# The mixer's closing LayerNorm and the router with tokens on partitions, the affine step and the modulation on the gathered rows

## The chip, the cores and the metric

The kernel runs on one core of a Trainium2 chip. The metric is the device time of one execution in microseconds (us), lower is better; a second number is the span that the profiler shows, from the first to the last instruction. The engines are TensorE (PE, with its weight loads as PEld), VectorE (DVE), ScalarE (ACT), GpSimd (POOL) and SyncE (SP), which issues nearly all DMAs, in its program's order, on one queue.

## The reference

Batch 1, 256 tokens (T), width D = 1024. Two layers of a hybrid block (convolution, retention, windowed attention) come first and are not touched. Then one layer of a second block:

```
mod = silu(c) @ w_ada + b_ada                    # sh1, sc1, gt1, sh2, sc2, gt2
x   = layer_norm(x, ln0_g, ln0_b)                # and ctx likewise
mo  = token_mixer(x * (1 + sc1) + sh1, ...)      # a recurrence over two directions, and a Fourier mix; closed by w_out
x   = layer_norm(alpha * x + gt1 * mo, ln1_g, ln1_b)
h   = x * (1 + sc2) + sh2
f   = moe_ffn(h)
out = layer_norm(alpha * x + gt2 * f, ln2_g, ln2_b)

def layer_norm(u, g, b):
    mean = u.mean(-1); var = ((u - mean) ** 2).mean(-1)
    return (u - mean) * rsqrt(var + 1e-5) * g + b

def moe_ffn(h):                                  # 32 experts, 4 of them for each token
    logits = h @ w_router + b_router
    top_val, top_idx = top_k(logits, 4); gates = softmax(top_val)
    # for each expert e and each of its tokens:
    u = h[token] @ w1[e] + b1[e]                 # 1024 -> 2048, glu and lin interleaved
    y = clamped_swiglu(u) @ w2[e] + b2[e]        # 1024 -> 1024
    out[token] += gate * y
```

All is fp32. An expert has 12 MB of weights, 32 experts 403 MB.

## The kernel before

**Layout.** Activations lie with channels on partitions: `xT` is [128, 8, 256], eight chunks of 128 channels, 256 tokens along the free dimension. Chunk c, partition p holds channel 128c + p.

**The scan.** The mixer's recurrence runs in turns, first for the context, then for the tokens. A turn has five levels: TensorE forms a product (`t1`), ScalarE evicts it, TensorE forms two more from it (`d1`, `d0`), and VectorE and ScalarE take these; other products of the turn are put between by `between(k)`. VectorE does work for later turns beside this, a step per level and direction, in `aside(i, k, d)`. The order on every engine is written by hand.

**The close of the mixer** (L1863 to L1899). The output projection runs in two parts for each pair of chunks: four spectral channel blocks first (L1872 through `project_out(i, range(NC, DC))`), then, when the recurrent part is ready (`cat_ready`), the other four. VectorE adds gate times projection to the scaled `xT` (L2516). LayerNorm then needs sums over channels, which lie on partitions: TensorE sums with a matrix of ones (`sums`, L1887), VectorE subtracts the mean (L2522), ScalarE squares (L2115), TensorE sums the squares (L1898), ScalarE takes the root (L2118), VectorE the reciprocal of a 128x256 row (L2525), and eight operations scale `xT` by it and by `ln1_g` (L2528).

**The router.** ScalarE makes `h3`, scaled by 1 + sc2 and shifted by a folded row, from each finished chunk (L3056). TensorE multiplies the router weights with it, experts on partitions, in four groups that lie on different partitions (L2810); ScalarE evicts (L3061), a product with a folding matrix adds the groups and turns tokens onto partitions (L2818), while 16 transposes turn `h3` itself (L2824) so that ScalarE can store `h_tok`, tokens on partitions (L3067). VectorE adds the router bias (L3151), finds the best four (L3155 to L3177), takes the odds that ScalarE has made (L3072, behind a table load for Exp), forms the gates and the rank of each token in its expert (L3182 to L3204) and writes the first selection, a 0/1 matrix for expert 0 (L3210).

**The lists.** Which expert is done in which pass is found on the chip. VectorE waits for `late_in` (nine DMAs: a table of constants and the two bias tables in four parts each), counts (L3233 to L3244); TensorE adds up (`list_ends`, L2871); VectorE goes on; after the first unit of pass 0 TensorE forms the lists (`list_jobs`, L2883) and starts the sums with the second bias (`start_sums`, L2857). The jobs tell SyncE which expert to load, from pass 2 on.

**The passes.** Each handles up to 64 (wide) or 32 (narrow) tokens of an expert: gather by a product with the selection (L2902), evict, turn (L2912), evict to `h_sel` by `take_rows` (L3084), four units of w1 (L2973 or L2981), the clamped SwiGLU on VectorE and ScalarE, turn of the hidden rows (L3008), two units of w2 (L3024 or L3030), and the scatter into eight accumulators. The gather for the next pass stands in the present one.

**The loads.** A unit is 2 MB, an expert six units. Eleven buffers take turns; SyncE issues unit n when the unit that held its buffer has been read (`e_unit`). The first eleven need no such wait, but each buffer's memory must be free of the mixer: units 0 to 3 follow the last third of w_out (L1379), 4 the logarithms of the group norm, 5 and 6 `cat_ready`; then come, behind `mo_done`, the lists and biases, units 7 and 8, and behind the finished LayerNorm units 9 and 10:

```
sp.wait_ge(g["mo_done"].sem, g["mo_done"].at(None, 4))
sp.dma_start(g["lists"][:, 0:LIST_WIDTH], g["lists_dram"]).then_inc(...)
... # eight more, b2 and b1, into late_in
early(7)
early(8)
sp.wait_ge(g["x_part"].sem, g["x_part"].at(None, DC))
early(9)
early(10)
```

At the end the last pass, a scatter, the residual and the closing LayerNorm follow, channels on partitions.

## Time and profile before

| | |
|---|---|
| median of the runs | 2590.49 us (2588.99 to 2592.03) |
| span of the profiled execution | 2586.8 us |
| TensorE busy | 2352.1 us, 91% of the span |
| VectorE, ScalarE, GpSimd busy | 972.0, 516.7, 124.4 us |
| DMA | 624.02 MB, mean 241 GB/s |
| chain that ended last | PE 73%, DMA 21%, ACT 2%, DVE 2% |

The busy shares are averages over very different stages: two hybrid layers, the mixer with its scan, and the passes over the experts, in which the DMA engines run at 428 GB/s. A time in a row is counted from the start of the span; the number behind it is a duration. In the chain of waits each piece was released by the one above it.

### The profile page before, as it was taken

To read this page: it belongs to the slowest core of one execution; us is meant where nothing else is said; L and a number is where in the kernel's file an instruction comes from. 1 tells how busy PE (TensorE), PEld (TensorE's weight loads), DVE (VectorE), ACT (ScalarE), POOL (GpSimd) and SP (SyncE) were. 2 spreads that over 40 slices of the span, in tenths; PEclk is the share of its full clock that TensorE was granted. 3 is DMA by queue.
4 is the path that set the end of the run, shared out by engine and by line. 5 is a ranking of instruction groups with operands and counts; after the bars stand their busy time and mean duration, and the time that the engine had idled before them with its cause. 6 is when DMAs were issued, how large, how long until landed. Compare 5 with 4: busy or idle time off the path is not lost.

```text
span 2586.8 us, 44102 instructions
## 1 busy us (share of the span) xinstructions
PE 2352.1 (91%) x19540; PEld 1645.6 (64%) x19540; DVE 972.0 (38%) x2057; ACT 516.7 (20%) x1134; POOL 124.4 (5%) x113
## 2 busy tenths in 40 slices
PE   8999999999999999999997798899788799778776
PEld 7888878888888887888887677533233233222223
DVE  2896363312398445322475654311111111111112
ACT  2111233300101223320234434211011011110001
POOL 0004000000001300000002321000000000000000
PEclk9999999999999999999999999999999999999998
DMA  7555333343555422326430003899999999999996
GB/s 267 206 197 194 120 108 107 122 154 139 201 208 211 163 98 98 130 103 226 160 119 3 4 4 140 355 422 427 428 427 428 428 428 428 428 428 428 428 428 257
DMA packets 136782, 624.02 MB, mean 241 GB/s; under 512 B 6801, under 2 KB 9233, under 8 KB 111633
## 3 DMA queue, kind: packets, MB, share of 16 engines
q1 hardware_dynamic: 136320, 620.87, 60.4%
q8 instruction: 154, 2.52, 0.4%
q10 hardware_dynamic: 272, 0.34, 0.0%
q14 instruction: 36, 0.29, 0.0%
HBM read 620.14 MB, written 1.05 MB: 240 GB/s over the span
## 4 chain that ended last, share of the span: by engine, by line
PE 73%; DMA 21%; ACT 2%; DVE 2%; issue 1%; SPq 0%; ACTq 0%; DVEq 0%
PE bank L284 26%; DMA extra<-in_w 12%; DMA ring<-in_w 9%; PE bank L515 6%; PE bank L1612 5%; PE bank L537 4%; PE bank L1563 4%; PE bank L2973 4%; PE bank L302 4%; PE bank L3024 2%; PE bank L2981 2%; PE bank L1872 1%; PE bank L413 1%; PE bank L3030 1%; PE bank L2902 1%
## 5 line engine op out<-in xcount | busy, mean ns | idle before, releaser
L284 PE MATMUL bank<-hT,ring 128*128 128x256 f32 x3008 | 661.7, 380 | 0.0
L284 PEld LDWEIGHTS bank<-hT,ring 128*128 128x128 f32 x3008 | 568.3, 190 | 82.7 <-issue 6.5
L916 DVE SCALAR_TENSOR_TENSOR a_buf<-v_pad,par,a_buf 128x256 f32<-128x256 f32 x480 | 191.3, 479 | 0.0
L1612 PE MATMUL bank<-ring 64*64 64x64 f32 (+1 forms) x5696 | 134.8, 230 | 27.9 <-issue 11.8
L2973 PE MATMUL bank<-ring,h_sel 128*64 128x512 f32 x576 | 135.3, 616 | 25.5 <-DMA ring<-in_w 25.5
L3281 DVE TENSOR_SCALAR early_late<-bank 128x256 f32<-128x256 f32 x34 | 14.4, 425 | 382.9 <-PE bank L2973 381.2
L1612 PEld LDWEIGHTS bank<-ring 64*64 64x64 f32 x5696 | 121.9, 138 | 43.9 <-issue 15.0
L3294 DVE TENSOR_SCALAR early_late<-bank 128x256 f32<-128x256 f32 x16 | 6.8, 425 | 367.3 <-PE bank L2981 367.3
L2973 PEld LDWEIGHTS bank<-ring,h_sel 128*64 128x64 f32 x576 | 42.0, 140 | 117.1 <-issue 84.7
L2981 PE MATMUL bank<-ring,h_sel 128*32 128x512 f32 x544 | 78.4, 691 | 40.8 <-DMA ring<-in_w 40.8
L537 PE MATMUL bank<-ro,ring 128*128 128x256 f32 x512 | 111.4, 379 | 0.0
L537 PEld LDWEIGHTS bank<-ro,ring 128*128 128x128 f32 x512 | 97.0, 190 | 13.8 <-issue 0.8
L2973 PE MATMUL bank<-extra,h_sel 128*64 128x512 f32 x400 | 92.2, 605 | 14.8 <-DMA extra<-in_w 14.8
L1563 PE MATMUL bank<-stack,ring 128*128 128x256 f32 x480 | 104.5, 379 | 0.0
L1563 PEld LDWEIGHTS bank<-stack,ring 128*128 128x128 f32 x480 | 91.1, 190 | 12.7 <-issue 0.3
L2981 PE MATMUL bank<-extra,h_sel 128*32 128x512 f32 x400 | 58.7, 705 | 30.5 <-DMA extra<-in_w 30.5
L2981 PEld LDWEIGHTS bank<-ring,h_sel 128*32 128x32 f32 x544 | 15.2, 117 | 98.7 <-DMA ring<-in_w 62.6
L2973 PEld LDWEIGHTS bank<-extra,h_sel 128*64 128x64 f32 x400 | 28.9, 138 | 76.6 <-issue 58.3
L1439 POOL TENSOR_TENSOR ring<-ring,mcons 128x256 f32<-128x256 f32 x80 | 62.4, 816 | 253.6 <-DVE ring L2385 253.6
L3103 ACT ACTIVATE early_late<-early_late 128x256 f32<-128x256 f32 x34 | 14.2, 417 | 302.5 <-DVE early_late L3281 302.5
L3024 PE MATMUL bank<-ring,hid_turned 128*64 128x512 f32 x304 | 68.1, 595 | 6.9 <-ACT hid_turned L3119 6.9
L2981 PEld LDWEIGHTS bank<-extra,h_sel 128*32 128x32 f32 x400 | 11.6, 121 | 75.2 <-DMA extra<-in_w 45.2
(518 smaller groups left out, 3057.2 us busy)
## 6 DMA issues: line engine op xcount, KB each, us to landing
ring<-in_w SPq DMA_DIRECT2D x105, 2048.0 KB, 48.1
extra<-in_w SPq DMA_DIRECT2D x70, 2048.0 KB, 48.0
ring<-in_w_in SPq DMA_DIRECT2D x66, 2048.0 KB, 7.9
last_buffer<-in_w SPq DMA_DIRECT2D x17, 2048.0 KB, 48.1
ring<-in_w_ada SPq DMA_DIRECT2D x12, 2048.0 KB, 8.1
ring<-in_w_ret_out SPq DMA_DIRECT2D x8, 2048.0 KB, 7.8
ring<-in_w_out SPq DMA_DIRECT2D x5, 2048.0 KB, 7.8
ring<-in_w_conv_out SPq DMA_DIRECT2D x4, 2048.0 KB, 8.1
```

Source lines behind the costliest of these rows:

```text
L284: mm = nc.tensor.matmul(out[:, j, :], w[:, k, col + j * P:col + (j + 1) * P], rhs[:, k, :], start=(k == 0), stop=(k == DC - 1))
L302: mm = nc.tensor.matmul(g["bank"][b][:, 0, :], lhs[:, k, :], rhs[:, k, :], start=(k == 0 and not more), stop=(k == DC // 2 - 1), skip_grou ...
L413: mm = nc.tensor.matmul(g["bank"][5 + v // 2][:, v % 2, :], g["rv"][:, j, h * RET_V + v * P:h * RET_V + (v + 1) * P], g["weighed"][:, h % ...
L515: mm = nc.tensor.matmul(out[:, j, :], ws[k // DC][:, k % DC, cols + j * P:cols + (j + 1) * P], rhs[:, k, :], start=(k == 0), stop=(k == n ...
L537: mm = nc.tensor.matmul(out[:, j, :], w[:, k, col:col + P], g["ro"][:, row * DC + k, :], start=(row == 0 and j == 0 and k == 0), stop=(row ...
L916: ins = nc.vector.scalar_tensor_tensor(out=y[:, c, :], in0=v[:, c, t:t + T], scalar=w, in1=y[:, c, :], op0=ALU.mult, op1=ALU.add)
L1439: nc.gpsimd.tensor_tensor(g["cut"][:, k, d * NC:(d + 1) * NC, :], g["MP"][:, d * NC:(d + 1) * NC, :], row(mask[:, k, d, :], NC), ALU.mult) ...
L1563: mm = nc.tensor.matmul(flat[(q + 3) % 4][:, 0:T], w[:, k, j * P:(j + 1) * P], g["stack"][:, k, lo:lo + T], start=(k == 0), stop=(k == DC ...
L1612: mm = nc.tensor.matmul(out[at:at + 64], lhsT[lo:lo + 64], rhs[lo:lo + 64], start=start, stop=stop, skip_group_check=not (start and stop))
L2973: mm = nc.tensor.matmul(half(flat[4 + b], side), rows[:, c, j // 2, :], w[:, at:at + UNIT], start=False, stop=final)
L2981: mm = nc.tensor.matmul(quarter(flat[4], q), rows[:, c, j // 2, :], w[:, at:at + UNIT], start=(j == 0 and k == 0), stop=final)
L3024: mm = nc.tensor.matmul(half(flat[7], side), rows[:, c, j, :], w[:, at:at + UNIT], start=(j == 0 and c == 0), stop=(j == 1 and c == 3))
```

## The change

LayerNorm's statistics move to where tokens are on partitions. While the output projection still runs, TensorE transposes each finished pair of chunks of the residual (`spread`) and multiplies it with the router weights, tokens on partitions; VectorE takes mean and variance from the transposes by `bn_stats` and `bn_aggr`; ScalarE stores `h_tok` normalised, with mean and root as per-partition bias and scale. The gain `ln1_g`, the bias `ln1_b` and the modulation no longer pass over `xT`: for the router they are folded into its weights and bias, in turn 0 of the scan (`fold_router`, with VectorE's part in `aside`), with the mean's share taken from the weights; for the experts they are applied to the gathered rows, per channel, by `take_rows`, now eight instructions. `xT` itself, which the last residual needs, is normalised later: the per-token factors are spread over partitions by four products (`spread_rows`, behind the first unit of pass 0) and two operations on VectorE, and ScalarE's eight rescalings take gain and bias. In a pass the eviction of the hidden rows now comes ahead of `take_rows`. SyncE's order and the buffers change with it: units 7 and 8 follow the spectral products and stand ahead of the lists and biases, units 9 and 10 follow these. The diff, cut to its core:

```
+    def fold_router():
+
+        pe.wait_ge(g["wr_set"].sem, g["wr_set"].at(None, 1))
+        for k in range(DC):
+            nc.tensor.matmul(flat[2][:, T:T + N_EXPERTS], ones, g["wr"][:, k, :], start=(k == 0), stop=(k == DC - 1),
+                             skip_group_check=True)
+            nc.tensor.matmul(flat[2][:, T + N_EXPERTS:T + 2 * N_EXPERTS], ones, g["wr_more"][:, k, :], start=False,
+                             stop=(k == DC - 1), skip_group_check=True)
+        for c in range(4):
+            for q in range(4):
+                at = T + 2 * N_EXPERTS + 4 * c
+                mm = nc.tensor.matmul(flat[2][32 * q:32 * q + 32, at:at + 4].rearrange("p (v h) -> p v h", v=2),
+                                      ident[:, c::4], g["folded"][:, 0:2, q::4], start=True, stop=True)
+        mm.then_inc(g["fold_done"].sem, g["fold_done"].one())
...
+            if k == 1 and turn == 0:
+                fold_router()
...
+            if k == 2 and turn == 0:
+                pe.wait_ge(g["fold_out"].sem, g["fold_out"].at(None, 1))
...
+    def spread(i):
+
+        for c in (2 * i, 2 * i + 1):
+            pe.wait_ge(g["mo_out"].sem, g["mo_out"].at(None, c + 1))
+            for t, bank, first, n in TURNED:
+                if first <= c < first + n:
+                    mm = nc.tensor.transpose(flat[bank][:, (c - first) * P:(c - first + 1) * P],
+                                             g["xT"][:, c, t * P:(t + 1) * P], ident)
+            if c in (3, 5, 7):
+                mm.then_inc(g["x_turned"].sem, g["x_turned"].one())
+        for c in (2 * i, 2 * i + 1):
+            for t in range(TC):
+                mm = nc.tensor.matmul(flat[4][:, t * N_EXPERTS:(t + 1) * N_EXPERTS], g["xT"][:, c, t * P:(t + 1) * P],
+                                      g["wr"][:, c, :], start=(c == 0 and t == 0), stop=(c == DC - 1), skip_group_check=True)
+        return mm
...
+        mm = project_out(i, range(NC, DC))
+    mm.then_inc(g["spectral_done"].sem, g["spectral_done"].one())
...
-    def sums(i):
-        for c in (2 * i, 2 * i + 1):
...
     for i in range(4):
-        project_out(i, range(NC)).then_inc(g["mo_done"].sem, g["mo_done"].one())
+        project_out(i, range(NC), (0,))
         if i:
-            sums(i - 1)
-    sums(3).then_inc(g["ln_sum"].sem, g["ln_sum"].one())
-    for c in range(DC):
-        if c % 2 == 0:
-            pe.wait_ge(g["res_squared"].sem, g["res_squared"].at(None, c // 2 + 1))
-        mm = nc.tensor.matmul(g["bank"][1][:, 0, :], ones, g["res_sq"][:, c, :], start=(c == 0), stop=(c == DC - 1))
-    mm.then_inc(g["ln_sum"].sem, g["ln_sum"].one())
+            spread(i - 1)
+        project_out(i, range(NC), (1,)).then_inc(g["mo_done"].sem, g["mo_done"].one())
+    spread(3).then_inc(g["route_done"].sem, g["route_done"].one())
...
+TURNED = ((0, 5, 6, 2), (1, 6, 6, 2), (0, 0, 0, 4), (1, 2, 0, 4), (0, 1, 4, 2), (1, 3, 4, 2))
...
-    v.tensor_scalar(g["folded"][:, 1, :], ln1_b, ALPHA, None, ALU.mult)
+    ln1_g = mp[:, MIX_PAR["ln1_g"]:MIX_PAR["ln1_g"] + DC]
+    v.tensor_scalar(g["folded"][:, 2, :], ln1_b, ALPHA, None, ALU.mult)
+    v.tensor_scalar(g["folded"][:, 3, :], ln1_g, ALPHA, None, ALU.mult)
+    v.tensor_tensor(g["folded"][:, 1, :], ln1_g, mod[:, SC2:SC2 + DC, 0], ALU.mult)
     settle(v.tensor_tensor(g["folded"][:, 0, :], ln1_b, mod[:, SC2:SC2 + DC, 0], ALU.mult))
...
+        if n == 0:
+            dve.wait_ge(g["moe_in"].sem, g["moe_in"].at(None, 3))
+            for out, par_row in (("wr_more", 0), ("wr", 1)):
+                ins = v.tensor_tensor(g[out][:, :, :], g["wr"][:, :, :],
+                                      g["folded"][:, par_row, :].unsqueeze(2).to_broadcast([P, DC, N_EXPERTS]), ALU.mult)
+            ins.then_inc(g["wr_set"].sem, g["wr_set"].one())
+        if n == 3:
+            dve.wait_ge(g["fold_done"].sem, g["fold_done"].at(None, 1))
+            a = T + 2 * N_EXPERTS
+            bias_row = g["moec"][:, MOE_CONST["b_router"][0]:MOE_CONST["b_router"][1]]
+            v.scalar_tensor_tensor(out=g["wr"][:, :, :], in0=row(flat[2][:, T:T + N_EXPERTS], DC), scalar=-1.0 / D,
+                                   in1=g["wr"][:, :, :], op0=ALU.mult, op1=ALU.add)
+            v.tensor_tensor(bias_row, flat[2][:, T + N_EXPERTS:a], bias_row, ALU.add)
+            v.tensor_copy(g["h_par"][:, :, :, :].rearrange("p c v h -> p (c v h)"), flat[2][:, a:a + 16]).then_inc(
+                g["fold_out"].sem, g["fold_out"].one())
...
+    def stats(m):
+
+        dve.wait_ge(g["x_turned"].sem, g["x_turned"].at(None, m + 1))
+        for t, bank, first, n in TURNED:
+            if first == (0, 4, 6)[m]:
+                ins = v.bn_stats(g["spreads"][:, t, m, :], flat[bank][:, 0:n * P])
+        return ins
+
     dve.wait_ge(g["x_scaled"].sem, g["x_scaled"].at(None, 1))
     for i in range(4):
+        if i >= 2:
+            stats(i - 2)
         dve.wait_ge(g["mo_done"].sem, g["mo_done"].at(None, i + 1))
         for j in range(2):
             c = 2 * i + j
             v.scalar_tensor_tensor(out=xT[:, c, :], in0=g["bank"][4 + i][:, j, :], scalar=mod[:, GT1 + c, 0:1], in1=xT[:, c, :],
                                    op0=ALU.mult, op1=ALU.add).then_inc(g["mo_out"].sem, g["mo_out"].one())
-    dve.wait_ge(g["mo_out"].sem, g["mo_out"].at(None, DC))
-    dve.wait_ge(g["ln_sum"].sem, g["ln_sum"].at(None, 5))
...
+    settle(stats(2))
+    for t in range(TC):
+        ins = v.bn_aggr(g["centre_spread"][:, t, 0:2], g["spreads"][:, t, :, :].rearrange("p m s -> p (m s)"))
+    ins.then_inc(g["var_set"].sem, g["var_set"].one())
...
-    g["buffers"] = [first[1], more[1], extra[:, 2], extra[:, 1], more[2], extra[:, 3], first[0], first[2], more[0], extra[:, 0],
-                    last[:, :]]
-    g["h3"] = shared[:, :].rearrange("p (c t) -> p c t", c=DC)
+    g["buffers"] = [first[1], more[1], extra[:, 2], extra[:, 1], more[2], extra[:, 3], first[0], extra[:, 0], last[:, :],
+                    first[2], more[0]]
...
     sp.wait_ge(mixer["cat_ready"].sem, mixer["cat_ready"].at(None, 2))
     early(5)
     early(6)
+    sp.wait_ge(g["spectral_done"].sem, g["spectral_done"].at(None, 1))
+    early(7)
+    early(8)
     sp.wait_ge(g["mo_done"].sem, g["mo_done"].at(None, 4))
     sp.dma_start(g["lists"][:, 0:LIST_WIDTH], g["lists_dram"]).then_inc(g["late_in"].sem, g["late_in"].one())
     for name, width in (("b2", D // GROUPS), ("b1", 2 * D_FF // GROUPS)):
         for q in range(GROUPS):
             sp.dma_start(g[name][q * N_EXPERTS:(q + 1) * N_EXPERTS, :],
                          g[name + "_dram"][0, :, q * width:(q + 1) * width]).then_inc(g["late_in"].sem, g["late_in"].one())
-    early(7)
-    early(8)
-    sp.wait_ge(g["x_part"].sem, g["x_part"].at(None, DC))
     early(9)
     early(10)
...
-    for k in range(DC):
-        q = k // 2
-        if k % 2 == 0:
-            pe.wait_ge(g["h_made"].sem, g["h_made"].at(None, q + 1))
-        mm = nc.tensor.matmul(flat[4][32 * q:32 * q + 32, 0:T], g["wr"][:, k, :], g["h3"][:, k, :],
-                              start=(k % 2 == 0), stop=(k % 2 == 1))
-    mm.then_inc(g["tiles_done"].sem, g["tiles_done"].one())
-
-    def sum_tiles():
-
-        pe.wait_ge(g["tiles_out"].sem, g["tiles_out"].at(None, 1))
-        for t in range(TC):
-            mm = nc.tensor.matmul(flat[6][:, t * N_EXPERTS:(t + 1) * N_EXPERTS], g["tiles"][:, t * P:(t + 1) * P],
-                                  g["ec"]("fold"), start=True, stop=True)
-        mm.then_inc(g["route_done"].sem, g["route_done"].one())
-
...
+    pe.wait_ge(g["turned_out"].sem, g["turned_out"].at(None, 1))
...
+    def spread_rows():
+
+        pe.wait_ge(g["rows_set"].sem, g["rows_set"].at(None, 1))
+        for n in range(4):
+            mm = nc.tensor.matmul(flat[7][:, n * P:(n + 1) * P], ones, g["diagonals"][:, n, :], start=True, stop=True)
+        mm.then_inc(g["rows_done"].sem, g["rows_done"].one())
...
     pe.wait_ge(g["sel_ready"].sem, g["sel_ready"].at(None, 0))
+    pe.wait_ge(g["turned_out"].sem, g["turned_out"].at(None, 2))
     gather(WIDE).then_inc(g["ga_done"].sem, 1)
     list_ends()
...
             if type(t) is int and t == 0 and j == 0:
                 list_jobs()
                 start_sums()
+                spread_rows()
...
-    for c in range(DC):
-        act.wait_ge(g["x_part"].sem, g["x_part"].at(None, c + 1))
-        ins = nc.scalar.activation(g["h3"][:, c, :], g["xT"][:, c, :], ACT.Identity, scale=g["mod"][:, SC2 + c, 0:1],
...
+    act.wait_ge(g["var_set"].sem, g["var_set"].at(None, 1))
+    nc.scalar.activation(g["centre_spread"][:, :, 2], g["centre_spread"][:, :, 1], ACT.Sqrt, bias=g["eps3"][:, 0:1]).then_inc(
+        g["root_set"].sem, g["root_set"].one())
+    act.wait_ge(g["shift_set"].sem, g["shift_set"].at(None, 1))
+    for n, (t, bank, first, width) in enumerate(TURNED):
+        rows = g["h_tok"][:, t].rearrange("p (c s i) -> p s c i", c=4, s=2)
+        at = 32 * (first % 4)
+        ins = nc.scalar.activation(rows[:, first // 4, :, at:at + 32 * width],
+                                   flat[bank][:, 0:width * P].rearrange("p (i c) -> p c i", c=4), ACT.Identity,
+                                   scale=g["centre_spread"][:, t, 2:3], bias=g["centre_spread"][:, t, 3:4])
+        if n in (1, len(TURNED) - 1):
+            ins.then_inc(g["turned_out"].sem, g["turned_out"].one())
...
     def take_rows(kind):
-        n = 4 * P if kind == WIDE else 2 * P
-        return nc.scalar.activation(g["h_sel"][:, 0:n], flat[6][:, 0:n], ACT.Copy)
+        for h in range(2):
+            for c in range(4):
+                at, n = (c * P + h * SLOTS, SLOTS) if kind == WIDE else (h * P + c * FEW, FEW)
+                ins = nc.scalar.activation(g["h_sel"][:, at:at + n], flat[6][:, at:at + n], ACT.Identity,
+                                           scale=g["h_par"][:, c, 1, h:h + 1], bias=g["h_par"][:, c, 0, h:h + 1])
+        return ins
...
+    act.wait_ge(g["rows_out"].sem, g["rows_out"].at(None, 1))
     for c in range(DC):
-        nc.scalar.activation(g["xT"][:, c, :], g["xT"][:, c, :], ACT.Identity, scale=ALPHA, bias=g["folded"][:, 1, c:c + 1])
+        nc.scalar.activation(g["xT"][:, c, :], g["xT"][:, c, :], ACT.Identity, scale=g["folded"][:, 3, c:c + 1],
+                             bias=g["folded"][:, 2, c:c + 1])
...
-        act.wait_ge(g["gb_done"].sem, g["gb_done"].at(t, 1))
-        take_rows(after).then_inc(g["gt_out"].sem, g["gt_out"].one())
         act.wait_ge(g["ht_done"].sem, g["ht_done"].at(t, 1))
         n = 2 * T if kind == WIDE else T
         nc.scalar.activation(g["hid_turned"][:, 0:n], flat[7][:, 0:n], ACT.Copy).then_inc(
             g["ht_out"].sem, g["ht_out"].one())
+        act.wait_ge(g["gb_done"].sem, g["gb_done"].at(t, 1))
+        take_rows(after).then_inc(g["gt_out"].sem, g["gt_out"].one())
...
-    dve.wait_ge(g["moe_in"].sem, g["moe_in"].at(None, 3))
+    spread = g["centre_spread"]
+    dve.wait_ge(g["root_set"].sem, g["root_set"].at(None, 1))
+    v.reciprocal(spread[:, :, 2], spread[:, :, 2]).then_inc(g["e_dve"].sem, g["e_dve"].one())
+    dve.wait_ge(g["e_dve"].sem, g["e_dve"].now(None))
+    v.scalar_tensor_tensor(out=spread[:, :, 3], in0=spread[:, :, 0], scalar=-1.0, in1=spread[:, :, 2], op0=ALU.mult,
+                           op1=ALU.mult).then_inc(g["shift_set"].sem, g["shift_set"].one())
     dve.wait_ge(g["route_done"].sem, g["route_done"].at(None, 1))
-    v.tensor_tensor(logit[:, :, :], flat[6][:, 0:TC * N_EXPERTS].rearrange("p (t e) -> p t e", t=TC),
-                    row(g["ec"]("b_router"), TC), ALU.add).then_inc(g["e_dve"].sem, g["e_dve"].one())
+    for t in range(TC):
+        ins = v.scalar_tensor_tensor(out=logit[:, t, :], in0=flat[4][:, t * N_EXPERTS:(t + 1) * N_EXPERTS],
+                                     scalar=spread[:, t, 2:3], in1=g["ec"]("b_router"), op0=ALU.mult, op1=ALU.add)
+    ins.then_inc(g["e_dve"].sem, g["e_dve"].one())
...
+    for n, (t, what) in enumerate(((0, 2), (1, 2), (0, 3), (1, 3))):
+        ins = v.tensor_scalar(g["diagonals"][:, n, :], g["c"]("ident"), spread[:, t, what:what + 1], None, ALU.mult)
+    ins.then_inc(g["rows_set"].sem, g["rows_set"].one())
...
+    dve.wait_ge(g["rows_done"].sem, g["rows_done"].at(None, 1))
+    settle(v.tensor_tensor(xT[:, :, :], xT[:, :, :], row(flat[7][:, 0:T], DC), ALU.mult))
+    v.tensor_tensor(xT[:, :, :], xT[:, :, :], row(flat[7][:, T:2 * T], DC), ALU.add).then_inc(
+        g["rows_out"].sem, g["rows_out"].one())
```

## Rows read from the trace of the kernel before

**Rows 1.** The page's 40 equal slices of the span: DMA rate in GB/s.
```profile
GB/s 267 206 197 194 120 108 107 122 154 139 201 208 211 163 98 98 130 103 226 160 119 3 4 4 140 355 422 427 428 427 428 428 428 428 428 428 428 428 428 257
```

**Rows 2.** Chain of waits, 2480 to 2590: start, duration, what.
```profile
2528.14 25.44 DMA extra<-in_w
```

**Rows 3.** Busy by stretch: length, PE, PEld, DVE, ACT, POOL, clock, DMA share, GB/s.
```profile
1637.00:1641.00 4.00, 2.00 (x10) 1.41 (x8) 1.46 (x1) 0.49 (x2) 0.00 (x0) 1.00 1.13 330
...
1658.70:1666.20 7.50, 7.50 (x50) 3.64 (x53) 1.53 (x9) 5.32 (x11) 0.00 (x0) 1.00 0.20 47
...
1674.00:1690.00 16.00, 15.28 (x82) 6.44 (x80) 3.94 (x12) 3.01 (x6) 0.00 (x0) 1.00 0.97 399
1690.00:2550.00 860.00, 718.94 (x5090) 264.13 (x5090) 102.37 (x327) 91.09 (x203) 0.00 (x0) 0.96 1.01 428
```

**Rows 4.** SyncE in order of time: start, duration of the issues, line, what, count.
```profile
1595.40 0.37 SPq L1379 DMA_DIRECT2D ring<-in_w_out  x1
...
1616.50 0.43 SPq L2716 DMA_DIRECT2D ring<-in_w  x1
1632.05 0.33 SPq L2740 DMA_DIRECT2D hid_turned<-in_lists_dram  x1
1632.42 3.68 SPq L2743 DMA_DIRECT2D b<-in_b_dram  x8
...
1664.43 0.33 SPq L2718 DMA_DIRECT2D ring<-in_w  x1
...
1687.37 0.33 SPq L2716 DMA_DIRECT2D ring<-in_w  x1
```

**Rows 5.** Chain of waits in scan turn 0.
```profile
1380.81 0.86 issue
```

**Rows 6.** Chain of waits behind the router: products of two shapes.
```profile
1652.75 0.45 PE bank L2836 x4
1653.20 0.36 PE bank L2839 x15
```

**Rows 7.** VectorE in order of time in scan turn 0.
```profile
1379.04 0.41 DVE L2443 TENSOR_TENSOR ring<-ring,bank 128x256 f32<-128x256 f32 x1
1379.37 0.35 DVE L2216 TENSOR_SCALAR kk<-m_k,mpar 128x256 f32<-128x256 f32 x1
```

**Rows 8.** Busy by stretch, two stretches of the low granted clock.
```profile
1655.00:1658.40 3.40, 3.40 (x12) 1.16 (x8) 1.78 (x11) 0.57 (x1) 0.00 (x0) 0.50 1.02 439
...
1641.30:1648.10 6.80, 5.01 (x18) 2.21 (x18) 3.26 (x8) 4.25 (x9) 0.00 (x0) 0.51 0.99 419
```

**Rows 9.** Chain of waits from the last output product to pass 0.
```profile
1632.02 1.74 PE bank L1887 x8
...
1654.07 0.43 DVE sel L3210 x2
...
1657.79 0.51 PE bank L2871 x2
...
1659.79 1.02 PE bank L2961 x8
```

**Rows 10.** DMA issues: what, count, KB each, us from issue to landing.
```profile
out_x<-xT SPq DMA_DIRECT2D x4, 256.0 KB, 2.4
...
hid_turned<-in_lists_dram SPq DMA_DIRECT2D x1, 165.5 KB, 5.8
...
b<-in_b_dram SPq DMA_DIRECT2D x1, 64.0 KB, 6.2
```

**Rows 11.** VectorE in order of time: first and last step of the counting.
```profile
1654.82 0.18 DVE L3233 TENSOR_TENSOR key_row<-tally,hid_turned 128x32 f32<-128x32 f32 x1
...
1656.79 0.16 DVE L3243 TENSOR_REDUCE key<-taller 128x1 f32<-128x8 f32 x1
```

**Rows 12.** Groups by line and shape, 1640 to 1668: busy us, mean ns.
```profile
L3097 ACT ACTIVATE xT<-xT,folded 128x256 f32<-128x256 f32 x8 | 3.3, 492 | 0.0
...
L3072 ACT ACTIVATE odds<-choice,few 128x32 f32<-128x32 f32 x2 | 0.6, 340 | 0.0
```

More of the change, by code:

```diff
@@ L1862, in mixer_tensor, with project_out @@
             g["gn_sum"].sem, g["gn_sum"].one())
-    def project_out(i, chunks):
-        for j in range(2):
+    def project_out(i, chunks, js=(0, 1)):
+        for j in js:
             col = (2 * i + j) * P
```

86 lines of the change are left out of this document (27 added, 59 removed).

## The prediction

> **What bounds the kernel now.** The slices of the page come first [rows 1]. From the 27th slice on the DMA engines move 422 to 428 GB/s without a break, to the end: the experts' weights stream in, 192 units of 2 MB. Ahead of that stand three slices with 3 and 4 GB/s (the mixer's scan) and two in which the stream begins. The end of the chain of waits [rows 2] says the same from the other side: the last unit lands at 2528.14 + 25.44 = 2553.6 and releases the closing work, which the change leaves as it is. So the span is the moment at which the stream runs without gaps, plus a fixed rest. A unit takes 2,097,152 B / 428 GB/s = 4.90 us [rows 3].
>
> Next, the busy time by stretch [rows 3] and SyncE's issues in order of time [rows 4]. From 1597 to 1658 the DMA is full: one unit of the mixer's output weights, issued at 1595.40, and the eleven units that the eleven buffers hold. It rests from 1658.7 to 1666.2, because unit 11 needs a buffer that pass 0 has read (issue at 1664.43), and has two smaller gaps up to 1690 (399 GB/s). Unit 15, issued at 1687.37 when pass 0 has read its first w2 unit, is the last one that the stream waits for: it can move some 1.9 us after its issue (as unit 11 did: issued 1664.43, moving at 1666.2), and the four units before it, one after another from 1658.7, would have been through at 1678.3. So each us by which pass 0 is earlier is one us of span, up to 1689.3 - 1678.3 = 11 us. What the mixer loses ahead of 1595 is lost in full.
>
> **Part 1, the router's folding in scan turn 0.** The chain of waits there runs through TensorE, with one gap of 0.86 us [rows 5] behind a product that ends at 1380.81, in which ScalarE evicts. The change puts 16 products with 128x128 weights and 16 with 32 columns of weights exactly there; each fp32 product is two instructions. In the chain [rows 6] the first kind comes every 0.111 us (0.45 for 4), the second every 0.024 us (0.36 for 15): 32 x 0.111 + 32 x 0.024 = 4.3 us, less the 0.86 = 3.5 us. VectorE scales the weights first, two 128x256 operations between the two updates for which TensorE then waits; such operations follow each other every 0.33 us there [rows 7], so +0.7 us. The three operations that take the folded sums stand beside 1.9 us of TensorE and cost nothing; without that cover 0.8 us. Sum 4.2 us, call it C. Bounds: all 64 instructions at the quick spacing give 1.4; a granted clock of 0.50 (the lower of the two levels, 1.2 of 2.4 GHz), as other stretches have it [rows 8], doubles the fold: 8.5. I take 4.2: the spacing is that of the same operand shapes. Nothing of the turns behind it is idle for another reason, so C moves everything, the eleven loads included. The two rows of 8 columns that are folded at the mixer's start precede a wait of VectorE's for TensorE: nothing, or 0.3 us.
>
> **Part 2, the close of the mixer.** Out go the sums, centring, squares, root, reciprocal, scaling, modulation, the transposed router and the transposes behind it: from 1632.0, where the last output product ends, to 1654.5, where the first selection is set [rows 9], 22.5 us. In come, between the output products, three rounds of 4 transposes and 8 router instructions (12 x 0.11 to 0.12 = 1.4 us each) against two rounds of sums at 0.86: the last output product is 2.6 us later. Behind it: residual 0.95, two transposes 0.45, two statistics 0.8, their merging 0.4, root, reciprocal and shift 0.8: 3.4 us. The statistics have no row; I take an eviction's 0.33 to 0.4 us each, bounds 0.3 and the reciprocal's 1.75. Then ScalarE evicts the six turned tiles (2.4), loads the Exp table (1.3, and 0.2 for the first use) and takes the odds (0.6): VectorE, which stands in order, waits for them until 8.0 and sets the selection 2.2 later, 10.2 us in all. Net 22.5 - 10.2 - 2.6 = 9.7 us earlier, before C. That is the gain the change is for.
>
> **Part 3, what is late next.** Units 7 and 8 now leave SyncE behind the spectral products, at about C+1617, ahead of the lists and the eight bias loads, which keep their place behind the last output product (C+1634.5 to C+1638.6). In the trace lists and biases were issued at 1632.05 to 1635.7 [rows 4] and landed 5.8 to 6.2 us later, while the result's 256 KB on an idle queue took 2.4 us [rows 10]: units issued before them, the last at 1616.50, were still moving. With two more units in front, the lists land 2 x 4.90 us later: 1637.9 + 9.8 + C = C+1647.7. The last bias load came 4.0 us behind the lists (1641.9), partly as it was issued 3.6 us later; the 0.55 MB alone take 1.7 us at the 330 GB/s of that stretch [rows 3]. I take 2.8: C+1650.5, bounds 1649.4 and 1651.7. VectorE waits for all nine in one place, right behind the selection, at C+1645.1. So 5.4 us of Part 2's gain, and any dearer statistics or evictions with it, vanish in that wait. Behind the waiting instruction on VectorE stands the counting that TensorE's two list products need, and TensorE, in order, holds the rank turn and the turn of the gathered rows behind these.
>
> The Trainium skill, page "DMA: Bandwidth & Descriptors", section "Queues, rings and completion order", says that on each DMA engine the descriptors of a queue are consumed in ring order. By it the lists land at C+1647.7; by 5.8 us after the issue, read as a fixed delay, they would be there at C+1640.4, and the wait would be gone (the first rival). The 5.8 against 2.4 us [rows 10] fits the rule.
>
> From the last landing to the first weights of pass 0: counting 2.2 [rows 11]; the list products to the turned rows 2.0 [rows 9]; then the rows' eviction, one instruction so far, which runs beside the 1.0 of the bias product. Now it is eight of 64 columns with scale and bias. Two of 32 columns take 0.55 [rows 12], so about 0.24 each and 2.1 together (bounds 1.6, eight at 0.2, and 3.3, as eight of 256 columns); 0.1 for the releases. Sum 6.4: C+1656.9, where the trace has 1660.8: -3.9 + C.
>
> **Part 4, in pass 0.** Behind the first unit TensorE spreads the two rows: 4 products, 8 instructions, +1.0 us. Their diagonals are ready 4 us before. VectorE's two 128x2048 operations (2.3 each, from 0.62 for 512 columns), ScalarE's eight rescalings (3.3 [rows 12]) and its table load (1.3) end 9.2 us after unit 1 begins; the first sigmoid was due 10.1 after it: nothing, and one for one if that 0.9 is overrun. In later passes the eight evictions (2 us) stand behind the hidden rows and beside w2's products, 3.7 us in the shorter kind: nothing. PE has slack there anyway, as it waits for DMA.
>
> **The clock.** TensorE now waits from about C+1648 to C+1652.7 for the lists. In the trace the granted clock was 0.50 from 1641.3 to 1648.1 (it had rested since 1639.0), and from 1655.0 to 1658.4 [rows 8], but 1.00 when pass 0 began. Now I expect part of pass 0's first unit at 0.50: 2.0 us, bounds 0 and 3.4 (half of 6.8).
>
> **Sum.** -3.9 + 4.2 + 1.0 + 2.0 = +3.3 us on a span of 2586.8, so 2590.1. The median of the runs, 2590.49, stands 3.7 above the span, for what lies around it: 2593.8 us. Its own range, from C of 2.7 to 5.2, the landing, the eviction and the clock: -2 to +8.
>
> **Rivals.**
> *The lists are not held up* by units 7 and 8. For it: the small loads are 0.55 MB on sixteen engines. Against: 5.8 us. Then pass 0 starts by Part 2: selection C+1644.7, gather 3.3 (at the low clock, as before), 2.1, 2.1: C+1652.3, so -8.5 + 4.2 + 1.0 = -3.3: 2587.2 us.
> *All of the gain*: that, and the fold lies beside other work (C 0.7). For it: TensorE has idle time in every level. Against: the place chosen has 0.86 us of it. -8.5 + 0.7 + 1.0 = -6.8: 2583.7 us. With the fold hidden but the lists late: -0.2, 2590.3.
> *Slower*: the nine small loads finish one after another behind unit 8, at 6 us behind the lists instead of 2.8, and VectorE's one wait takes the last. For it: 4.0 us in the trace even with the queue draining. Against: most of that was issue time. Each us counts once: +3.3 + 3.2 = +6.5, 2597.0 us; it is decisive from 4.7 us on.
>
> **How the numbers follow.** A measurement here can tell 0.2%, 5.2 us, from no change. Chances: the likeliest case 0.42, lists on time 0.17, all of the gain 0.19, the slower rival 0.22. Faster by more than that needs the third case, less a little: 0.18. Slower: the fourth, and a quarter of the first (a dearer fold or clock): 0.32. Within: 0.50. The range 2581 to 2601 takes in the full gain and the slower rival with 4 us more, and leaves two or more rare ends at once outside.
>
> **What would show it.** Scan turn 0 longer by about 4 us; issues of units 7 and 8 near 1621; lists landing some 13 us after their issue; VectorE's longest wait in the close ended by a DMA, not by an engine; pass 0's first unit at about 1661 with a clock below 1.00; the end of the stream later by 3 us. A fold that adds under 1 us, or a first selection followed at once by the counting, would prove the sum wrong.

## The result, and the profile after

The changed kernel takes 2603.0 us (median of 7 runs, 2596.0 to 2608.6), the kernel before 2592.0 us in the runs beside them (7 runs, 2587.6 to 2595.4): ratio 1.0041, 95% interval 1.0029 to 1.0053. 2593.8 us was forecast, with a range of 2581 to 2601: too low by 9 us, and outside. A second set of runs gave 2601.8 us and 1.0034 (1.0023 to 1.0045).

The profiled execution has a span of 2594.4 us, 7.6 over the 2586.8 of before; in a second pair of traces the spans were 2600.3 and 2592.8 us, 7.5 apart. The slices are nearly those of [rows 1]; the one in which the stream starts is lower, 123 against 140:

```profile
GB/s 267 204 199 192 124 103 115 113 162 130 213 208 197 163 98 98 130 113 227 160 106 3 4 4 123 358 421 428 427 427 427 427 427 427 428 427 427 426 428 261
```

So the stream again sets the end, and what counts is when it has no gaps. SyncE in order of time in the changed kernel, as in [rows 4]:

```profile
1602.88 0.37 SPq L1379 DMA_DIRECT2D ring<-in_w_out  x1
...
1624.45 0.43 SPq L2754 DMA_DIRECT2D extra<-in_w  x1
1624.93 0.43 SPq L2754 DMA_DIRECT2D last_buffer<-in_w  x1
1641.81 0.33 SPq L2781 DMA_DIRECT2D hid_turned<-in_lists_dram  x1
1642.17 3.68 SPq L2784 DMA_DIRECT2D b<-in_b_dram  x8
...
1694.49 0.33 SPq L2754 DMA_DIRECT2D ring<-in_w  x1
```

The output weights leave 7.5 us later than before (1602.88 against 1595.40): that much is lost before the close begins. The last line is unit 15, 7.1 us later. Between them the chain of waits, against [rows 9]:

```profile
1639.97 1.82 PE bank L1890 x8
...
1645.43 13.50 DMA b<-in_b_dram
...
1661.15 0.58 PE bank L2892 x2
...
1663.15 1.06 PE bank L2933 x4
...
1664.54 2.18 ACT h_sel L3109 x7
...
1666.77 3.65 PE bank L2995 x16
...
1673.20 1.09 PE bank L2885 x8
```

The last output product ends at 1641.8. Before, VectorE began to write the selection 22.1 us behind it; now it begins 10.1 us behind it and is done at 10.6, and then the chain goes through a bias load, which lands at 1658.9. VectorE's longest wait in the close is for it:

```profile
DVE key_row L3269 <- DMA b<-in_b_dram: 6.2, 1, 6.2
```

Pass 0's first unit starts at 1666.8, 25.0 us behind the last output product instead of 28.7, and the two spread rows (1673.20) put 1.1 us behind it.

Each trace falls into the same pieces, in the table with those of the experiments: the start of the scan (VectorE's first update), the scan up to the issue of the output weights, from there to the end of the last output product, from there to pass 0's first unit, and the rest of the span. All but the last column are us of the one profiled execution; the last one has the median of the kernel's runs and of the kernel before in the runs beside them.

| kernel | scan starts | scan | products | to pass 0 | rest | span | median, beside before |
|---|---|---|---|---|---|---|---|
| before | 1369.1 | 226.3 | 36.6 | 28.7 | 926.1 | 2586.8 | |
| before_again | 1373.8 | 224.0 | 36.6 | 28.0 | 930.3 | 2592.8 | 2594.3, 2590.2 |
| the change | 1370.8 | 232.1 | 38.9 | 25.0 | 927.6 | 2594.4 | 2603.0, 2592.0 |
| again | 1373.4 | 234.6 | 38.9 | 25.3 | 928.1 | 2600.3 | 2601.8, 2591.9 |
| units_behind | 1372.7 | 232.5 | 38.9 | 18.9 | 927.6 | 2590.6 | 2594.0, 2591.9 |
| other_queue | 1371.6 | 231.7 | 38.9 | 35.0 | 930.5 | 2607.7 | 2611.9, 2591.9 |
| fold_sums | 1374.5 | 228.7 | 38.9 | 25.4 | 931.1 | 2598.5 | 2598.6, 2591.9 |
| fold_hole | 1372.0 | 228.5 | 38.9 | 25.2 | 930.2 | 2594.8 | 2596.5, 2590.2 |
| hole_lists | 1374.4 | 228.5 | 38.9 | 18.1 | 928.7 | 2588.6 | 2587.9, 2590.2 |
| turn_first | 1372.3 | 227.2 | 38.9 | 20.1 | 928.9 | 2587.4 | 2589.2, 2590.2 |
| lists_last_before | 1371.1 | 224.3 | 36.6 | 27.9 | 924.9 | 2584.8 | 2590.4, 2592.0 |
| warm | 1374.2 | 229.0 | 38.9 | 20.1 | 932.3 | 2594.4 | 2589.1, 2592.0 |
| warm_rows | 1369.8 | 226.7 | 38.9 | 19.3 | 927.7 | 2582.4 | 2586.9, 2592.0 |
| pad_before | 1369.9 | 228.0 | 36.6 | 27.9 | 925.6 | 2588.1 | 2593.1, 2591.3 |
| rows | 1371.9 | 228.2 | 38.9 | 17.6 | 929.2 | 2585.7 | 2587.6, 2591.3 |

### The profile page after: what moved, and what is told of

Same layout as the page of the kernel before. It is cut to its first block, busy times and chain, and to the rows that moved or that the text cites. A ratio compares the mean times of both kernels' runs of the same rounds, so it can differ in the third digit from the quotient of the medians.

```text
span 2594.4 us, 44444 instructions
## 1 busy us (share of the span) xinstructions
PE 2351.8 (91%) x19592; PEld 1648.2 (64%) x19592; DVE 975.2 (38%) x2068; ACT 574.4 (22%) x1361; POOL 124.5 (5%) x113
## 4 chain that ended last, share of the span: by engine, by line
PE 73%; DMA 22%; ACT 2%; DVE 2%; issue 1%; POOL 0%; SPq 0%; ACTq 0%; DVEq 0%
PE bank L284 26%; DMA extra<-in_w 13%; DMA ring<-in_w 8%; PE bank L515 6%; PE bank L1612 4%; PE bank L537 4%; PE bank L1563 4%; PE bank L2995 4%; PE bank L302 4%; PE bank L3049 2%; PE bank L3003 2%; PE bank L3055 1%; PE bank L1890 1%; PE bank L413 1%; PE bank L2942 1%
## 5 line engine op out<-in xcount | busy, mean ns | idle before, releaser
L2995 PE MATMUL bank<-ring,h_sel 128*64 128x512 f32 x608 | 144.2, 621 | 30.5 <-DMA ring<-in_w 29.6
L2995 PE MATMUL bank<-extra,h_sel 128*64 128x512 f32 x368 | 83.3, 596 | 11.9 <-DMA extra<-in_w 11.9
L3109 ACT ACTIVATE h_sel<-bank,h_par 128x64 f32<-128x64 f32 (+1 forms) x272 | 80.5, 409 | 7.7 <-PE bank L2933 7.7
```

Source lines behind the costliest of these rows:

```text
L2995: mm = nc.tensor.matmul(half(flat[4 + b], side), rows[:, c, j // 2, :], w[:, at:at + UNIT], start=False, stop=final)
L3109: ins = nc.scalar.activation(g["h_sel"][:, at:at + n], flat[6][:, at:at + n], ACT.Identity, scale=g["h_par"][:, c, 1, h:h + 1], bias=g["h_ ...
```

## The experiments

### The two kernels once more

Unchanged, for a second trace of each.

> The changed kernel once more, to have a second profiled execution. The first had a span of 2594.4 us, while five of its seven executions had spans from 2600.2 to 2606.8 with a lower mean clock (0.974 to 0.979). Theory (the clock): where this trace is longer, the extra time lies in stretches of the scan and of pass 0 whose granted clock is below 1.00 though the first trace shows 1.00 there, and stretches at 1.00 in both agree within 0.2 us; span 2594 to 2607. Rival (the stream): the extra time lies behind 1720 us, in units that land every 4.93 us or more instead of 4.90.

> The kernel before once more, for a second profiled execution. In the executions of the changed kernel and its variants so far the scan began at 1370.8, 1373.4, 1372.7, 1371.6 us; in the one trace of before at 1369.1, though nothing ahead of it changed but two rows of 8 columns. Theory (chance): stretches of a granted clock below 1.00 fall here or there in each execution; this trace begins its scan between 1369 and 1374 too, and its scan up to the issue of the output weights takes 226 to 229 us. Rival (the change lengthens what lies ahead of the scan): again 1369 within 0.3.

Median 2594.3 us for the kernel before against itself (ratio 1.0014, 1.0001 to 1.0028): differences of 0.15% are not to be trusted here. The scan of before started at 1373.8 in its second trace, 4.7 us later than in the first and later than in either trace of the changed kernel. One place where the granted clock differs is the stretch from 1000 to 1012, in code that the change leaves alone; in the first trace of before and in the second:

```profile
1000.00:1012.00 12.00, 9.20 (x45) 7.20 (x44) 5.12 (x8) 3.32 (x5) 0.00 (x0) 1.00 0.13 49
```

```profile
1000.00:1012.00 12.00, 9.20 (x36) 6.99 (x37) 3.91 (x5) 3.32 (x5) 0.00 (x0) 0.81 0.15 54
```

How much of the 4.7 us such stretches make up is not shown. So the start of the scan varies from execution to execution, and the first trace of before was an early one; the scan itself does not: 232 to 235 us in the four traces that hold the whole fold there, 224 to 226 in three of before. The second trace of the changed kernel is 5.9 us longer than the first: 2.6 ahead of the scan, 2.5 in it, 0.3 up to pass 0 and 0.5 behind, so it is not the stream that is slower.

### The queue

units_behind undoes the order alone:

```diff
-    sp.wait_ge(g["spectral_done"].sem, g["spectral_done"].at(None, 1))
-    early(7)
-    early(8)
     sp.wait_ge(g["mo_done"].sem, g["mo_done"].at(None, 4))
...
+    early(7)
+    early(8)
     early(9)
```

> Undoes one part of the change: units 7 and 8 leave SyncE behind the lists and bias loads again, all else as changed. Theory (the queue): lists and biases land 6 to 10 us after the first issue instead of 17, VectorE's wait for them is under 1 us instead of 6.2, pass 0's first unit starts some 6 us earlier against the end of the last output product (about 19 us behind it instead of 25), and the time is 5 to 6 us under the changed kernel's. Rival (small loads slow by themselves, the wait is there whatever stands in front): last landing still 15 us or more after the first issue, time unchanged within 1 us.

2594.0 us, 7.8 under the changed kernel in the same set. The DMA issues of the changed kernel and of units_behind (what, count, KB each, us from issue to landing):

```profile
hid_turned<-in_lists_dram SPq DMA_DIRECT2D x1, 165.5 KB, 13.2
b<-in_b_dram SPq DMA_DIRECT2D x4, 32.0 KB, 12.9
```

```profile
hid_turned<-in_lists_dram SPq DMA_DIRECT2D x1, 165.5 KB, 3.3
b<-in_b_dram SPq DMA_DIRECT2D x4, 32.0 KB, 2.8
```

10 us for two units in front, which is 2 x 4.90, and pass 0 starts 6.1 us earlier: the wait was the place in the queue.

lists_last_before puts the same order into the kernel before (units 7 and 8, then the lists, all at the old moment).

> The kernel before, with one swap: units 7 and 8 are issued ahead of the lists and bias loads instead of behind them, at the same moment (behind the last output product). It is the changed kernel's order in the old close. Theory (the order costs only where the lists are what VectorE waits for; in the old close they had until 22.5 us behind the last output product): the last bias load lands some 10 us later, 19 to 20 us behind the last output product, VectorE's wait stays an engine's, pass 0's first unit starts 28 to 28.8 us behind the last output product as before, time unchanged within 2 us. Rival (the landing counts wherever it stands): pass 0 starts 3 us or more later, time 3 to 6 us more.

Time unchanged (ratio 0.9990, 0.9978 to 1.0003), pass 0 at 27.9 us, though the lists land 9 us later than the 5.8 us of [rows 10]:

```profile
hid_turned<-in_lists_dram SPq DMA_DIRECT2D x1, 165.5 KB, 14.7
```

The order was harmless as long as the selection came 22 us behind the last output product. The faster close itself made it cost.

other_queue issues the nine loads from ScalarE (`act.dma_start` for `sp.dma_start`, at the same moment).

> Lists and bias loads are issued by ScalarE on its own queue, at the same moment (behind the last output product), while units 7 and 8 stay ahead on SyncE's. Theory (ring order: what waits is the place in SyncE's queue): they land within 6 us of their issue, the wait of 6.2 us is gone, less some 2 us by which nine issues on ScalarE hold up the root: 3 to 4 us faster than the changed kernel. Rival (the 16 engines serve what is oldest, or bandwidth alone counts): the last still lands 15 us or more after the first issue, and with the 2 us the time is 0 to 2 us longer.

The theory was wrong; the rival had the late landing right and the time wrong: 2611.9 us, 10 us over the changed kernel, not 0 to 2. Units 9 and 10 now leave SyncE at that moment too (1642.28 and 1642.64), as nothing stands ahead of them any more. The lists took 10.1 us and the biases more, the last landing 27 us behind the last output product, when all eleven units were through:

```profile
b<-in_b_dram ACTq DMA_DIRECT2D x4, 64.0 KB, 20.3
hid_turned<-in_lists_dram ACTq DMA_DIRECT2D x1, 165.5 KB, 10.1
b<-in_b_dram ACTq DMA_DIRECT2D x4, 32.0 KB, 13.6
```

The eight bias loads, issued within 3.8 us, took 11.8 to 23.4 us each, and from 1650 to 1666 the DMA engines moved 337 to 426 GB/s all the while: the 0.55 MB of the nine loads came through in small shares beside the units, instead of behind a fixed number of them. The Trainium skill, page "DMA: Bandwidth & Descriptors", section "Queues, rings and completion order", says that each DMA engine takes turns between queues, a whole packet at a time; these landings agree with it, though no run showed the single turns.

### The fold

fold_sums moves VectorE's scaling ahead of the scan and adds the rows up there, so that TensorE makes one product of 64 columns instead of 16 of 32 (32 instructions to 2):

```diff
-        for k in range(DC):
-            nc.tensor.matmul(flat[2][:, T:T + N_EXPERTS], ones, g["wr"][:, k, :], start=(k == 0), stop=(k == DC - 1),
...
+        nc.tensor.matmul(flat[2][:, T:T + 2 * N_EXPERTS], ones, g["wr_sums"][:, :, :].rearrange("p n e -> p (n e)"),
+                         start=True, stop=True)
```

fold_hole takes all of it out of the scan: VectorE's part to where it waits 8.9 us for a shift, TensorE's behind a projection, the results taken in behind VectorE's last shift.

> The fold with less work in the same place: VectorE multiplies and adds up the router's rows ahead of the last shifts, before the scan, and TensorE makes one product of 64 columns (2 instructions) instead of 16 of 32 columns (32); the 16 small products stay. Theory (the fold costs what it issues): scan turn 0 grows by 0.5 to 1.5 us instead of 5.9, time 4.5 to 5.5 us under the changed kernel's. Rival (most of the 5.9 is the clock that falls there anyway, 0.66 between 1375 and 1380 us in the kernel before): it grows by 3 to 4 us still, time 2 us under.

> The fold taken out of the scan: VectorE scales and adds up the router's rows while it waits 8.9 us for the first shift, TensorE makes one product of 64 columns and the 16 small ones behind a projection ahead of the scan, VectorE takes the results in after its last shift. Theory (what the scan issues is what it loses, 5.4 to 8.3 us from scan start to the issue of the output weights against before): that stretch is 226 to 227.5 us again, the start of the scan 0.6 to 1 us later, time 4.5 to 6 us under the changed kernel's. Rival (the scan is longer for its clock, which falls whatever is in it): the stretch stays at 229 us or more, time 2 to 3 us under.

2598.6 and 2596.5 us: ratios 1.0022 (1.0013 to 1.0032) and 1.0023 (1.0014 to 1.0032), against 1.0034 and 1.0041 with the fold as changed. So by the ratios the time fell by 3 to 5 us, though the intervals still overlap. In turn 0, from first update to the second turn's, before took 18.6 and 17.9 us, the changed kernel and again 24.5, fold_sums 18.7, fold_hole 18.5: the fold's 5.9 us are gone; the whole stretch in fold_hole, 228.5 us, lies between its theory and its rival. VectorE's work was not free where fold_sums put it, between shifts that set the pace: there it lies in the chain of waits.

What the 5.9 us were, from the chain in the changed kernel, where [rows 5] had a gap of 0.86:

```profile
1380.06 0.95 DVE wr L2326
1381.01 0.73 DVE kk L2237
1381.74 0.34 DVE ring L2479
...
1382.82 0.34 PE bank L1651 x2
1383.16 0.22 PE bank L1653 x2
...
1386.74 0.43 PE bank L1653 x2
1387.16 0.59 PE bank L1658 x32
1387.75 6.51 PE bank L1612 x188
```

and the busy time by stretch (the clock is the third number from the end):

```profile
1382.00:1385.00 3.00, 2.88 (x52) 2.81 (x53) 0.47 (x2) 1.77 (x6) 0.32 (x1) 1.00 0.02 5
1385.00:1391.00 6.00, 6.00 (x140) 5.92 (x141) 1.79 (x7) 0.65 (x2) 0.00 (x0) 0.55 0.01 3
```

TensorE first waits for VectorE's scaling, which lies in the chain for 1.3 us (1379.73 to 1381.01). Then two instructions come every 0.22 us, the 0.111 of [rows 6]; at 1385.6 the granted clock falls and the pairs take 0.43: the fold's products take 4.9 us (1382.82 to 1387.75). Part of the scan's own work behind them is slower too, 6.51 us for 188 products, where 192 took 4.7 in the kernel before:

```profile
1381.67 1.61 PE bank L1612 x64
...
1383.51 3.10 PE bank L1612 x128
```

But the low clock is not the fold's alone. The kernel before had a low stretch in this turn as well, in its first trace, and none in its second (18.6 and 17.9 us):

```profile
1375.00:1380.00 5.00, 5.00 (x182) 5.00 (x182) 2.39 (x8) 0.85 (x3) 5.00 (x8) 0.66 0.01 3
```

With the fold out of the scan the clock still fell there (0.71 from 1377 to 1382 in fold_hole). So the runs show that the fold in its place costs 5.9 us; how these divide between instructions, wait and clock is read from the chain; no run separates them.

A rest of 2 to 3 us stays in the scan of every kernel with the fold moved out (226.7 to 229.0 against 224.0 to 226.3). pad_before adds 17 products on constants to the kernel before, ahead of the scan.

> The kernel before, with 17 products (34 instructions) on TensorE behind a projection ahead of the scan, of the sizes that fold_hole has there, on constants, read by nobody. In three traces of the kernels before the stretch from scan start to the issue of the output weights took 226.3, 224.0 and 224.3 us, in five with the fold moved out of the scan 226.7 to 229.0, some 2 us of it in the seventh turn, where TensorE waits for nothing that the profile shows. Theory (where TensorE's instructions lie in its stream counts): with the stream shifted the stretch takes 226.5 to 229 us, and the seventh turn 29 to 30 instead of 27.2 to 27.7; time 3 us over before. Rival (what else the change did, in other engines or memory): 224 to 226.3 us, time within 1.5 us of before.

The stretch came to 228.0 us, the seventh turn to 28.8. So a shift of TensorE's instructions by itself goes with the longer stretch, but the time (2593.1 against 2591.3, ratio 1.0001, 0.9989 to 1.0014) doesn't show it, and it is one trace: why the scan is 2 us longer stays open.

### Both undone, and on from there

hole_lists is fold_hole with lists and biases issued ahead of units 7 and 8, right behind the spectral products.

> Fold taken out of the scan as in fold_hole, and lists and bias loads issued ahead of units 7 and 8, right behind the spectral products. Theory (the two losses are separate and add up; pass 0 sets the end of the stream): first unit of pass 0 some 18.5 to 19 us behind the last output product, span 2580 to 2586, time 2587 to 2589, 3 to 5 us under the kernel before. Rival (one loss covers part of the other, or the stream has its own floor): no faster than before within 1 us.

2587.9 us, ratio 0.9991 (0.9980 to 1.0002). Against the 1.0034 of the changed kernel's second set that is 0.43%, some 11 us; units_behind alone took off 0.27% and fold_hole 0.11%, so the two together give about their sum. Pass 0 starts at 18.1 us.

turn_first has TensorE turn the gathered rows ahead of the list products.

> hole_lists, and TensorE turns the gathered rows ahead of the two list products and the rank turn instead of behind them. Theory (behind the gather the order on TensorE is on the path): first unit 0.5 to 1.2 us earlier than in hole_lists against the last output product; time 0.5 to 1 us under hole_lists. Rival (the wait for the number of turns or for the bias products takes its place): first unit at the same distance, time the same.

No gain: 2589.2 us, 20.1 us to pass 0. But in its trace the granted clock was 0.50 from 1650 to 1656, over the reordered products, and the first unit took 4.7 us instead of 3.65: what the order itself is worth is not shown. warm keeps TensorE at work while it waits for the map.

```diff
+    for n in range(9):
+        nc.tensor.matmul(flat[7][:, 0:T], ones, g["xT"][:, n % DC, :], start=True, stop=True)
     pe.wait_ge(g["chosen"].sem, g["chosen"].at(None, 1))
```

> hole_lists with nine products of 256 columns whose result nobody reads, on TensorE behind the last router product, where it waits 4.1 us for the chosen map. They are 3.9 us at the clock of 1.00. Theory (the granted clock falls because TensorE rests there, and what follows is slower for it): granted clock 1.00 up to 1652 where hole_lists has 0.73 and 0.60, the gather takes 1.9 to 2.2 us instead of 3.0, pass 0's first unit 16 to 17 us behind the last output product instead of 18.05, time 1 to 2 us under hole_lists. Rival (the clock falls in the later pauses anyway, or has fallen already, and the nine products run at half of it): the map waits for them, first unit 19 us or later.

The rival was nearer: 20.1 us to pass 0 instead of 18.1. hole_lists first, then warm:

```profile
1646.00:1650.00 4.00, 1.84 (x9) 1.87 (x9) 1.87 (x11) 3.97 (x8) 0.00 (x0) 0.50 0.95 318
1650.00:1656.00 6.00, 5.22 (x47) 2.45 (x46) 4.00 (x22) 1.06 (x4) 0.00 (x0) 0.60 1.01 431
1656.00:1662.00 6.00, 4.46 (x28) 1.85 (x29) 2.23 (x12) 2.98 (x10) 0.00 (x0) 1.00 1.01 421
```

```profile
1646.00:1650.00 4.00, 3.83 (x37) 3.10 (x35) 2.09 (x13) 3.98 (x6) 0.00 (x0) 1.00 0.99 302
1650.00:1656.00 6.00, 4.11 (x24) 1.36 (x24) 4.01 (x22) 1.01 (x4) 0.00 (x0) 0.58 1.01 429
1656.00:1662.00 6.00, 5.38 (x22) 2.48 (x20) 2.24 (x12) 2.99 (x10) 0.00 (x0) 0.57 1.02 433
```

The clock held at 1.00 through the wait for the map and fell in the next pauses, so that the gather and the list products, where TensorE is what the rest waits for, ran at the low level. The time (ratio 0.9984, 0.9972 to 0.9996) can't be told from that of hole_lists.

warm_rows and `rows` give the gathered rows of pass 0 to VectorE, with and without warm's nine products (`halves_of(1)` is the scale per channel, `halves_of(0)` the bias):

```diff
-    take_rows(WIDE).then_inc(g["gt_out"].sem, 1)
...
+    settle(v.tensor_tensor(rows, flat[6].rearrange("p (c h s) -> p c h s", c=4, h=2), halves_of(1), ALU.mult))
+    v.tensor_tensor(rows, rows, halves_of(0), ALU.add).then_inc(g["gt_out"].sem, 1)
```

> warm, and in pass 0 VectorE applies scale and bias to the gathered rows in two operations of 512 columns, ahead of the extra lists, instead of ScalarE in eight of 64 columns (2.47 us in hole_lists). Theory (the eviction is on the path, nothing beside it): two operations at 0.7 us, so 1.0 us earlier than warm, 15 to 16 us behind the last output product, time 1 us under warm. Rival (VectorE's list work is late there and the rows wait for it): 0.5 us or less earlier, or later.

> hole_lists with VectorE's two operations for the gathered rows of pass 0, without the nine products of warm. Theory (the nine products moved the low clock from before the selection to the gather and the list products behind it, 3.0 to 3.7 us and 2.8 to 3.5 us): first unit 17 to 18 us behind the last output product instead of 19.3 in warm_rows, time 1 us under warm_rows, 5 to 6 us under before. Rival (the place of the low stretch is chance): first unit 19 us or more, time as warm_rows.

2586.9 us, ratio 0.9981 (0.9972 to 0.9991), and 2587.6 us, ratio 0.9982 (0.9972 to 0.9992). Two operations take the place of one group, here `rows`, then hole_lists:

```profile
1655.07 0.69 DVE L3290 TENSOR_TENSOR h_sel<-bank,h_par 128x512 f32<-128x512 f32 x1 [0.66 <-PE bank L2933]
1655.80 0.69 DVE L3291 TENSOR_TENSOR h_sel<-h_sel,h_par 128x512 f32<-128x512 f32 x1
```

```profile
1657.36 2.47 ACT L3109 ACTIVATE h_sel<-bank,h_par 128x64 f32<-128x64 f32 x8 [1.06 <-PE bank L2933]
```

Pass 0 starts at 17.6 us in `rows`, 19.3 in warm_rows, though their times are the same, so what the nine products cost is seen in the traces alone. `rows` is the change as it could have been: 0.5 to 0.6% faster than the change, and 0.18% faster than the kernel before, which is little more than the 0.14% by which that kernel differed from itself.

## Why the prediction was wrong

- **What bounds the kernel: right.** Unit 15 is issued 7.1 us later, the span is 7.6 longer; 1 us of pass 0 was about 1 us of span. The rest behind pass 0's start is not quite fixed: 926.1 and 930.3 us in the two traces of before.
- **Part 1, the fold: the term that failed.** 4.2 us were summed, 5.9 came in turn 0, and the scan as a whole grew by 5.8 us against the first trace of before (7.9 as a mean of four traces against three of before). The spacing of the products was right. Too small were VectorE's scaling (1.3 in the chain, 0.7 taken) and the products, whose clock fell halfway (4.9, with 4.3 taken), and the work behind them was slower as well; the doubled fold was a bound that I had named and not taken. fold_hole and fold_sums show that the fold was the cause of the 5.9. "C moves everything" failed too: some 2 us of the scan's growth lie behind turn 0, stay with the fold moved out, and are not explained.
- **Part 2, the close: right.** Forecast 10.2 us from the last output product to the finished selection and 2.6 us more between the products; measured 10.6 and 2.3. The statistics (0.76 for two) cost what an eviction does.
- **Part 3, the lists: mechanism right, size at its far bound.** Forecast was a last landing 15.9 us behind the last output product, bounds 14.8 and 17.1; it came at 17.1, and the wait at 6.2 us instead of 5.4. units_behind and lists_last_before show the queue to be the cause and the earlier selection the condition.
- **From the landing to pass 0: 7.8 us instead of 6.4.** The counting took its 2.2. The list products to the turned rows took 3.1 instead of 2.0, at a granted clock of 0.50, and the eight evictions 2.5 instead of 2.1:

```profile
1661.00:1664.00 3.00, 2.85 (x12) 2.18 (x12) 1.76 (x11) 0.00 (x0) 0.00 (x0) 0.50 1.02 431
```

- **Part 4: right.** The spread rows cost 1.1 us, the rest nothing: ScalarE's and VectorE's work there delayed nothing.
- **The clock: right in kind, and absent by luck.** 2.0 us were put on pass 0's first unit. In both traces of the changed kernel it ran at 1.00 (3.65 us for 16 instructions, as before), and the low stretch ended ahead of it, behind the list products. In the three other traces in which VectorE waits for the same loads, other_queue, fold_sums and fold_hole, it took 2.0 to 2.3 us more; the last two:

```profile
1667.44 5.65 PE L2995 MATMUL bank<-ring,h_sel 128*64 128x512 f32 x16 [0.66 <-ACT h_sel L3109]
```

```profile
1664.60 5.93 PE L2995 MATMUL bank<-ring,h_sel 128*64 128x512 f32 x16 [0.66 <-ACT h_sel L3109]
```

There unit 15 was issued 29.7 to 30.0 us behind the start of that unit, in the changed kernel 27.7. So the term has the right size and comes in some executions only.

Summed over the two first traces: +3.3 forecast, +7.6 measured. The fold and the scan with it give 1.6 of the difference, the start of the scan 1.7, which varies by more than that in before alone, the landing and what follows it 2.7, the clock 2.0 less, and the rest is spread over the passes. The other half of the miss lies between the traces and the medians. The forecast added 3.7 us "for what lies around" the span, but each of the seven runs of the changed kernel took 1.8 us more than its span; the rest of the 3.7 was that the traced execution of before was faster than its median. That of the changed kernel, 2596.2 us, was the second fastest of seven, 6.8 below their median. Pairs of traces differ by 7.6 and 7.5 us, medians by 11.0 and 9.9: what these 2.4 to 3.4 us are stays open. And the runs beside the changed kernel had 2592.0 for the kernel before, not 2590.5.

Of the rivals, lists on time and the full gain came true as mechanisms, but in other kernels and without their times: units_behind took 2594.0 us where 2587.2 were given, hole_lists, which had both, 2587.9 where 2583.7 were given. The slower one, nine loads one after another, did not happen on SyncE's queue; on ScalarE's it did.

## What to carry to other kernels

When a step is made shorter, ask at once which transfer is needed next, and what stands ahead of it in its queue: an order that costs nothing under a wait of 22 us costs 6 us under one of 10. Small loads that somebody waits for go ahead of the large ones, on the same queue. Constants that depend on the weights and the first inputs alone are best folded where an engine waits for another reason, and in as few instructions as the sum allows, not in the innermost chain.

## What was not expected of the hardware

- Nine small loads on a queue of their own, beside a queue with 2 MB units, landed later than behind two units in the same queue: 27 us against 17 us behind the last output product.
- Work that fills one pause keeps the granted clock at 1.00 there, but the low stretch came in the next pauses and lasted past 1656 us, over products that the path needs: 2 us later in that trace, in a time (2589.1 us) that can't be told from hole_lists'. The list products up to the turned rows took 3.0 us in both traces with the nine products and 1.7 in hole_lists and `rows`, which lack them. In turn_first, which lacks them too, these products ran at 0.50 as well, so the nine products are not the only way there.
- Two executions of the same kernel differed by 4.7 us before the scan started; in the stretch from 1000 to 1012 the granted clock was 0.81 in the later one and 1.00 in the earlier.
